# State copies split into interleaved rows, and three changes of order, in a two-layer hybrid decoder step

## The diff under test

The copies of state are described by another pattern: before, equal neighbouring pieces of at most 8 KB in order; after, with `apart` = 2, all even pieces first and then all odd ones, and for the two smallest kinds 16 pieces of about 16 KB in order. In the order of events, `turn_mix` of the first layer's second row block comes behind `hid_out`; what stands beside gap 8 of the second layer (`fold` 1,1 and `second_prompt` 0) comes ahead of that gap's decode steps; and `soft` of the window moves from behind the last window keys (gap 19) to just ahead of the first rows of chunk 10 (gap 20).

```diff
@@ in even_order
-            13: [("turn_mix", 0, 0), ("spread", "a"), ("mixed", 0, 1)], 14: [("a_norm", 2), ("turn_mix", 0, 1)],
-            15: [("hid_out", 1, 0), ("hid_out", 1, 1), ("soft", "b")]}
+            13: [("turn_mix", 0, 0), ("spread", "a"), ("mixed", 0, 1)], 14: [("a_norm", 2)],
+            15: [("hid_out", 1, 0), ("hid_out", 1, 1), ("turn_mix", 0, 1), ("soft", "b")]}
@@ in odd_order
         early, late = take.get(gap, (0, 0))
+        if gap == 8:
+            order += extra.pop(8)
         decode(order, dec, early)
         order += extra.get(gap, [])
@@
     assert not dec and order[-2:] == [("probs", 29), ("output", 29)]
+    order.remove(("soft", "w"))
+    order.insert(order.index(("rows", 1, 10, 0)), ("soft", "w"))
@@ in build
         def moved(name, n):
             src, dst = ins["state_" + name], outs["s_" + name]
             old, new = src.shape[2], dst.shape[2]
-            pieces = next(k for k in range(1, new) if (new - 1) % k == 0 and (new - 1) // k * n <= PART)
-            m = (new - 1) // pieces * n
-            return [(bass.AP(dst.tensor, dst.offset + b * new * n, [[m, pieces], [1, m]]),
-                     bass.AP(src.tensor, src.offset + (b * old + old - new + 1) * n, [[m, pieces], [1, m]]))
+            apart, rows, m = PIECES[new - 1, n]
+            return [(bass.AP(dst.tensor, dst.offset + b * new * n, [[m, apart], [apart * m, rows], [1, m]]),
+                     bass.AP(src.tensor, src.offset + (b * old + old - new + 1) * n, [[m, apart], [apart * m, rows], [1, m]]))
                     for b in range(NB)]
 
+        PIECES = {(1024, 512): (2, 128, 2048), (511, 512): (2, 73, 1792), (127, 512): (1, 16, 4064), (511, 128): (1, 16, 4088)}
```

## The computation

```python
def even_layer(x, ...):                       # layer 0
    z = rmsnorm(x, pre_w) @ w_in              # 1024 x 3652
    ...                                       # attention A and B over own or cached keys
    mix = concat([oa * silu(ga), ob * silu(gb)])
    y = x + rmsnorm(mix @ w_out, post_w)

def odd_layer(x, ...):                        # layer 1
    parts = split_cols(rmsnorm(x, pre_w) @ w_in, ODD_SPLITS)      # 1024 x 6924
    ...
    kc, vc = compress(k_cmp, ...), compress(v_cmp, ...)           # gelu(blocks @ w1) @ w2
    oc = nsa_attention(...)                   # C: compressed, selected blocks, window of 512
    od = dilated_attention(qd, kd_all, vd_all, ...)               # D: 3 window/dilation pairs
    mix = concat([oc * silu(gc), od * silu(gd)])
    y = x + rmsnorm(mix @ w_out, post_w)
    keep = lambda a, w: a[:, a.shape[1] - min(w, a.shape[1]):]    # new state: window shifted by one
    return y, (kcr, vcr, ksel, vsel, keep(kw_all, 512), keep(vw_all, 512),
               *[keep(a, w) for each of k, v of the D pairs, w = 128, 512, 2048])
```

## Baseline

| | before |
|---|---|
| median of three runs | 786.02 us (782.58 to 787.88) |
| the profiled execution | 784.21 us, span 782.4 us |
| busy: TensorE, VectorE, ScalarE, GpSimd | 706.9, 409.9, 220.7, 163.5 us |
| moved by DMA | 213.09 MB, mean 272 GB/s |
| packets | 67,827; 61,880 of them under 8 KB |
| queue of GpSimd (software_dynamic) | 20,320 packets, 142.55 MB, 49.5% of 16 engines |
| queue of the sync engine (hardware_dynamic) | 47,288 packets, 69.64 MB, 25.8% of 16 engines |

### One profiled run, no edit

One profiled execution on the slowest core, in us unless ns is written; L12 is line 12 of the kernel. 1 busy time (PEld: TensorE's weight loads), 2 busy tenths in 40 slices (PEclk: granted clock), 3 DMA queues, 4 the chain that ended last, 5 costly groups with the idle time before them and its releaser, 6 DMA issues.

```text
span 782.4 us, 12528 instructions
## 1 busy us (share of the span) xinstructions
PE 706.9 (90%) x4785; PEld 380.2 (49%) x4785; DVE 409.9 (52%) x1052; ACT 220.7 (28%) x620; POOL 163.5 (21%) x202
## 2 busy tenths in 40 slices
PE   6989999889998999889999896999995979999896
PEld 4455444444554334345645543655552435564543
DVE  3223989999968883434342335445638334331313
ACT  6243032323214200023352522232410133332222
POOL 0614311022330235432010312321231002001000
PEclk9989999999999999999999999999997989999998
DMA  8667799589895877995983794968799948857901
GB/s 304 216 215 270 289 364 348 196 293 424 302 341 168 304 229 269 373 347 186 361 284 108 261 324 164 342 264 328 283 388 399 342 147 327 307 169 275 327 2 57
DMA packets 67827, 213.09 MB, mean 272 GB/s; under 512 B 5056, under 2 KB 28784, under 8 KB 61880
## 3 DMA queue, kind: packets, MB, share of 16 engines
q0 software_dynamic: 20320, 142.55, 49.5%
q1 hardware_dynamic: 47288, 69.64, 25.8%
q10 hardware_dynamic: 160, 0.11, 0.0%
HBM read 206.24 MB, written 64.68 MB: 346 GB/s over the span
## 4 chain that ended last, share of the span: by engine, by line
PE 61%; DVE 19%; DMA 10%; ACT 5%; issue 4%; POOL 2%; DVEq 0%; SPq 0%; ACTq 0%
PE psum L941 28%; PE psum L1007 10%; DMA ring<-in_w_in_odd 5%; PE psum L952 4%; DVE SA L2434 4%; PE psum L871 4%; PE psum L1096 3%; DVE ring L2431 2%; PE psum L922 2%; PE psum L1062 2%; PE psum L1329 2%; DMA ring<-in_cache_a_v,index_a 2%; DVE PD L2431 1%; PE psum L1250 1%; DMA PD<-in_cache_a_k,index_a 1%
## 5 line engine op out<-in xcount | busy, mean ns | idle before, releaser
L941 PE MATMUL psum<-ring,XB 128*128 128x512 f32 (+3 forms) x760 | 329.6, 587 | 14.4 <-DMA ring<-in_w_in_odd 12.1
L941 PEld LDWEIGHTS psum<-ring,XB 128*128 128x128 f32 x760 | 144.6, 195 | 172.5 <-issue 155.3
L1007 PE MATMUL psum<-Z,ring 128*128 128x512 f32 x256 | 117.0, 602 | 1.5 <-issue 1.2
L1007 PEld LDWEIGHTS psum<-Z,ring 128*128 128x128 f32 x256 | 46.8, 191 | 61.8 <-issue 60.8
L1563 ACT ACTIVATE Z<-psum,stat 128x512 f32<-128x512 f32 (+3 forms) x38 | 24.1, 635 | 172.8 <-PE psum L941 171.7
L1902 DVE TENSOR_TENSOR RT<-Z,const 128x128 f32<-128x128 f32 (+6 forms) x43 | 11.5, 268 | 107.1 <-ACT Z L1563 96.2
L952 PEld LDWEIGHTS psum<-ring,XB 128*8 128x8 f32 x1664 | 40.9, 90 | 18.1 <-issue 16.9
L1727 ACT ACTIVATE SM<-SM,stat 128x128 f32<-128x128 f32 (+4 forms) x56 | 26.9, 480 | 78.5 <-DVE stat L2091 77.4
L952 PE MATMUL psum<-ring,XB 128*8 128x128 f32 (+3 forms) x1664 | 47.6, 267 | 1.5 <-ACTq L1544 1.5
L922 PE MATMUL psum<-ring,XB 128*128 128x512 f32 (+1 forms) x72 | 32.3, 598 | 2.3 <-DMA ring<-in_w_in_even 1.5
L1585 ACT COPY Z<-psum 8x128 f32<-8x128 f32 (+3 forms) x104 | 26.2, 252 | 25.6 <-PE psum L952 21.8
(11 more groups left out here) (382 smaller groups left out, 895.0 us busy)
## 6 DMA issues: line engine op xcount, KB each, us to landing
ring<-in_w_in_odd SPq DMA_DIRECT2D x9, 2048.0 KB, 15.6
ring<-in_w_in_even SPq DMA_DIRECT2D x6, 2048.0 KB, 11.8
ring<-in_cmp_w SPq DMA_DIRECT2D x4, 2048.0 KB, 9.0
ring<-in_w_in_odd SPq DMA_DIRECT2D x8, 1024.0 KB, 18.9
out_s_d_k<-in_state_d_k POOLq DMA_DIRECT2D x8, 1022.0 KB, 9.8
out_s_d_v<-in_state_d_v POOLq DMA_DIRECT2D x8, 1022.0 KB, 11.3
Z<-in_cmp_w POOLq DMA_DIRECT2D x5, 1024.0 KB, 7.8
ring<-in_state_d_v POOLq DMA_DIRECT2D x5, 1024.0 KB, 8.3
```

The costliest lines, as they stand in the source:

```text
L941: last = mm(out[:, 0:n], xT[:, k, t * 128:(t + 1) * 128], w[:, k * n:(k + 1) * n], start=k == 0, stop=k == KT - 1)
L1007: last = mm(out[:, h * 512:(h + 1) * 512], w[:, (r % 16) * CH + h * 128:(r % 16) * CH + h * 128 + 128], rowsT[:, at:at + 512], start=r == ...
```

## Measured

The kernel now needs 27.8% more time.

The change makes the kernel 28% slower: 1005.2 us (median of 10 runs, 997.55 to 1013.63) against 785.92 us (10 runs), ratio 1.278, 95% interval 1.273 to 1.284. A ratio is worked out from the runs in the chip's fast state (eight of the ten after) and not from the two medians given, so the two can differ by a few tenths of a per cent.

A forecast was written before the change was run, and what follows sets the result against it. TensorE was taken as the limit (706.9 us busy of 782.4). Terms 8 + 1 + 2.5 = 11.5 us, nearly all reaching the end, gave 786 - 11.5 = 774.5; predicted 775 us, range 765 to 786.

The forecast's parts named there:

- The step on the weights: Second layer, 590 to 632 us: shorter copy packets give weights a larger DMA share, removing some 8 of 12.1 us waiting.
- the slow clock: Second layer, product after the long weight load: 8.63 us instead of 6.87 at clock 0.74; about 1 us won.
- The early work of gap 8: Second layer: moving this work ahead attacks TensorE's 3.7 us wait for the first compression's partial-product sum; 2.5 us won.
- The strongest way to the slower side: Shorter packets slow copies on full engines; weights at 593 us some 5 us later, gathers late: 792 us; over 1% slower 0.11.

## Review

### Why the prediction was wrong

- **The main cause, which was not seen.** The new pattern makes 2 the outermost dimension of the large copies, and a copy is spread over as many DMA engines as that dimension lets it: two, each with 1 MB of a 2 MB copy, 128 packets of 0.309 us or 39.6 us. The trace shows a stretch of 16 us in which the DMA share is 0.15 of sixteen engines while TensorE and VectorE nearly stand still, and within it 5 us in which exactly two packets are in motion for 96% of the time; gathers behind a copy in the queue of GpSimd land after 44 to 47 us in place of about 8. With the same pattern in 16 passes (`apart` = 16 for the two large kinds of copies) the kernel took 780.7 us, in 4 passes 800.5 us (one run), in 2 passes 1005.2 us; and in 2 passes with exactly the data packets that the copies had before, 1018.1 us (one run). So neither the length nor the number of the packets makes the loss, but the number of engines that share a copy.
- This agrees with the Trainium skill, "DMA: Bandwidth & Descriptors", section "Why a DMA increments its semaphore by 16 and not by 1": the number of engines is the largest of at most 16 that divides the slowest dimension, other than 1, of both sides. The counts of 4-byte packets in the traces fit it for 2, 4 and 16 passes (45,024, 18,432 and none more than before).
- **The step that failed** was that the change to the pattern was read as a change of packet size only, from long packets to packets of 7 to 8 KB, with the spread over the engines left as it was. The diff's dimensions held the answer; the profile of before could not show it, since there each copy was cut in sixteenths (its packets of 65,408 bytes are each a sixteenth of 1,022 KB).
- **The step on the weights** was wrong too: that long packets of the copies hold up the second layer's weights, so that shorter ones give the weights a larger share of the DMA engines and take some 8 us off the 12.1 us of waiting. The copies were joined into 64 KB packets, as assumed. But with packets of 8 KB on all 16 engines the weights' queue holds 30.3% of the engines from 592 to 632 us (31.4% before), the load on the chain takes 36.7 us (38.0 before, 37.6 with the order alone changed), and TensorE still waits 13.4 us for these weights (12.1 before, 14.4 with the order alone). The engines were full either way (share 1.02 and 1.01), and dividing the bytes into shorter packets relieved next to nothing. Where a copy has only two engines, the waiting fell differently with the length of its packets, in one profiled run each: TensorE waited 179.7 us for weights with 64 KB packets and 39.3 us with short ones, VectorE 46.9 and 91.5 us for the gathers of cached keys, at about the same time in all.
- **About 1 us of the slow clock** was not won. The product behind that load took 8.63 us before, 9.02 us with the order alone and 9.50 us with 16 passes. The clock of 0.74 that the prediction set beside the 8.63 us is that of 590 to 610 us; while the product ran, from 631 to 640 us, it was 0.83.
- **The early work of gap 8, 2.5 us.** Right in mechanism: TensorE's wait for the first compression's sum fell from 3.7 to 0.6 us. The three changes of order together are worth 0.45% (0.06% to 0.83%), about 3.5 us of 785.4 (4.9 us by the medians); which share each has was not separated. With the copies in 16 passes besides, the gain was 0.81% (0.44% to 1.18%), about 6.4 us (4.8 us by the medians), where 11.5 us were forecast for the whole.
- **The strongest way to the slower side** was slower copies and late gathers, at 792 us. Late gathers it was, but not for the reason given: they were priced for shorter packets on full engines, at some 5 us once, when the gathers of cached keys landed after 43.6 us in the median (7.9 before), behind copies that had two engines each.
- **Where the 224 us of the span went.** The last matmul of the first product in the compression of the samples' keys and values began at 434.8 us in place of 348.8, so 86 us were lost up to there, where single copies follow single gathers; the other 138 us came after. Part is the clock: for the same matmuls TensorE was busy 731.8 us in place of 706.9, since it stood still more and the granted clock fell, to 0.874 of full speed on average from 0.971; from 131 to 136 us, after some time without a matmul, it was 0.50, the lower of the two levels, 1.2 GHz. How the rest is divided between gathers that wait behind copies in their own queue and weights that share the copies' engines was not measured apart.

### What to carry to other kernels

Read a DMA's access pattern for its outermost dimension before its packet size: a cut that put 2 on the outside left 14 of 16 engines out and cost 28%, while the same pieces in 16 passes cost nothing. A DMA share near 1/8 while engines wait for data is the sign of it (a small multiple of 1/8 where several such copies run at once), and a jump in tiny packets is another. A delay is not priced in proportion: look how far ahead the loads are requested, as gathers some 9 us later cost VectorE 10.8 us of waiting here and gathers some 36 us later 91.5 us.

### What the runs showed of the hardware

- From 8 KB up a packet of GpSimd's queue took time in proportion to its bytes: 8,192 bytes 0.309 us (26.5 GB/s), 65,536 bytes 2.42 to 2.54 us in the medians of three kernels (26 to 27 GB/s). Joining copies up to 64 KB gained nothing measurable: 780.6 us with it and 780.7 without.
- In GpSimd's queue a copy in few passes brought extra packets of 4 bytes, 45,024, 18,432 and 5,376 of them in three kernels, each exactly the number that one gets from one packet to each engine without a part in the copy for each row that a working engine has. The trace does not name the engines that took them. One takes about 9 ns.
- The profile's row for the time from issue to landing of the copies themselves (14.2 us in the median for the 2 MB copies of keys in the change) does not show the 40 us. In the kernel all copies count up one semaphore, so an earlier one's increments can stand for a later one's landing; that this is the reason was not tested. The loads behind them show the delay.
